# Chunk inverse of a gated delta rule: from seven groups of tiled products per chunk to four that span two chunks

## The edit

The 64 chunks' inverse keeps its algebra but is laid out in four bursts per chunk over two chunks. GpSimd and ScalarE form a second decay matrix (tB, EB), and VectorE writes M in both orientations from the scores product (MT slots 0 and 1), so n0's transposing products go. Burst 1 squares chunk s's matrix and runs the fifth level of chunk s-1; burst 2 runs level 2 of chunk s and the last factor of chunk s-1; bursts 3 and 4 run levels 3 and 4, and burst 4 also brings the first factor of chunk s+1 into place. kk joins burst 2, z1 burst 3, z5 burst 4. Instead of by costs, the pieces are placed by position: every attention block but the last ends in a burst and has two or three more, evenly spaced, inside. The masks grow from five to seven, and the gate stage writes one more kind of row to HBM.

```diff
-UNITS = (("n0", "z1"), ("l1",), ("z2",), ("l2",), ("z3",), ("l3",), ("z4",), ("l4",), ("l5", "kk"), ("l6", "z5"))
+UNITS = ("b1", "z4", "b2", "b3", "z2", "b4", "z3")
+WITHIN = {"z4": 0.3, "z2": 0.6, "z3": 0.6}
+def half_step_of_units(NCH, NBLK, HB):
+    n = 4 * NCH + 7
+    ends = [n * (b + 1) // (NBLK - 1) for b in range(NBLK - 1)]
+    burst = []
+    for b in range(NBLK - 1):
+        k = ends[b] - len(burst)
+        burst += [b * HB + (i + 1) * HB // k - 1 for i in range(k)]
...
+            def product(slot, weights, moving):
+                for e in range(2):
+                    for rows, cols, h in quads(e):
+                        i = pe.matmul(XY[cols, h, slot], weights(rows, h), moving(rows, h), start=True, stop=True)
+                return i
+            def level(k):
+                w, ni = W[k % 2], NI[k % 2]
+                product(0, lambda r, h: w[r, h, 2], lambda r, h: w[r, h, 0])
+                product(2, lambda r, h: w[r, h, 0], lambda r, h: w[r, h, 2])
+                return product(1, lambda r, h: ni[r, h], lambda r, h: w[r, h, 1])
+            def burst1(s):
...
+                if s < NCH:
+                    product(0, lambda r, h: MT[r, h, 1], lambda r, h: MT[r, h, 0])
+                    i = product(2, lambda r, h: MT[r, h, 0], lambda r, h: MT[r, h, 1])
+                if s >= 1:
+                    product(3, lambda r, h: W[0][r, h, 0], lambda r, h: W[0][r, h, 2])
+                    i = product(1, lambda r, h: NI[0][r, h], lambda r, h: W[0][r, h, 1])
+                i.then_inc(p_b1, 1)
+            def burst2(s):
...
+                    i = level(1)
...
+                    i = product(3, lambda r, h: NI5[r, h], lambda r, h: X5[r, h])
-            def n0(s):
...
-                for pairs in PAIRS:
-                    for pair in pairs:
-                        for p, h in pair:
-                            i = pe.matmul(XY[half(p), h, 2], W[0][half(p), h, 0], msk[half(p), 0, :], start=True, stop=True)
-                i.then_inc(p_n0, 1)
+            def burst3(s):
...
+                level(2).then_inc(p_b3, 1)
+            def burst4(s):
...
+                    i = level(3)
...
+                    i = product(3, lambda r, h: NIT[r, h], eye_of)
+                i.then_inc(p_b4, 1)
@@ VectorE
             def kk(cc):
...
-                dve.tensor_tensor(slots(W[0][:, :, 0]), byslot(ZQ[:, :, 1]), byslot(EA[cc % 2][:]), ALU.mult).then_inc(v_a0, 1)
+                dve.tensor_tensor(MT[:, :, 0], ZQ[:, :, 1], EA[:], ALU.mult).then_inc(v_a0, 1)
+                dve.wait_ge(e_b, cc + 1)
+                dve.scalar_tensor_tensor(out=MT[:, :, 1], in0=ZQ[:, :, 1], scalar=-1.0, in1=EB[:],
+                                         op0=ALU.mult, op1=ALU.mult).then_inc(v_a0, 1)
...
+            def with_eye(cc):
+                dve.wait_ge(v_a0, 2 * (cc + 1))
+                dve.tensor_tensor(NIT[:], MT[:, :, 1], eye, ALU.add).then_inc(v_nt, 1)
@@ GpSimd
-                pool.tensor_tensor(BS[:], msk[:, 2 + 2 * ph:3 + 2 * ph, :].to_broadcast([128, 4, 64]), col(c.BETA, cc, 64), ALU.mult).then_inc(g_bs, 1)
...
+                    pool.wait_ge(e_b, cc)
+                pool.tensor_tensor(tB[:], col(c.GC, cc, 64), GR[:, 1], ALU.subtract).then_inc(g_t, 1)
...
+                pool.tensor_tensor(tB[:], tB[:], mskb[:, ph:ph + 1, :].to_broadcast([128, 4, 64]), ALU.add).then_inc(g_t, 1)
@@ ScalarE
-                act.activation(out=EI[cc % 2][:], in_=tE[:], func=AF.Exp).then_inc(e_i, 1)
+                act.activation(out=EI[:], in_=tE[:], func=AF.Exp).then_inc(e_i, 1)
+                act.activation(out=EB[:], in_=tB[:], func=AF.Exp).then_inc(e_b, 1)
@@ placing on every engine
-                for k in range(pieces(hh)):
+                for k in range(due[hh]):
                     next(delta, None)
```

More of the change, by code:

```diff
@@ L1 @@
+import collections
 import contextlib
-import itertools
 import math
@@ L631, in gate_pe @@
                           start=True, stop=True).then_inc(gt_mm, 1)
+            pe.wait_ge(gt_b, 2)
+            for ph in range(2):
+                pe.matmul(ps[0:NT * 4, 7, hs(2 + ph)], Gt[:, ph].rearrange("p m h -> p (m h)"), c.cst[:, 2 + ph, :],
+                          start=True, stop=False)
+                pe.matmul(ps[0:NT * 4, 7, hs(2 + ph)], gab[:, 1, ph].rearrange("p m h -> p (m h)"), c.cst[:, 0, :],
+                          start=False, stop=True).then_inc(gt_mm, 1)
         def gate_act():
@@ L679, in gate_sp @@
         def gate_sp():
[L680 to L684, removed]
+            sp.wait_ge(gt_ev, 3)
+            for ph in range(2):
+                for dst, src in ((c.gr_s[ph, :, 0], grow[0:NT * 4, 0, ph]), (c.gr_s[ph, :, 1], growb[0:NT * 4, ph]),
+                                 (c.eg_s[ph], grow[0:NT * 4, 1, ph])):
+                    sp.dma_start(out=dst.rearrange("q m (h i) -> (m h) q i", h=4),
+                                 in_=src.rearrange("p (q i) -> p q i", q=2)).then_inc(gt_out, 16)
         def pe_program():
@@ L947, in stage_proj @@
         c.nc.all_engine_barrier()
-UNITS = (("n0", "z1"), ("l1",), ("z2",), ("l2",), ("z3",), ("l3",), ("z4",), ("l4",), ("l5", "kk"), ("l6", "z5"))
[L953 to L976, removed]
+UNITS = ("b1", "z4", "b2", "b3", "z2", "b4", "z3")
[7 more added lines that the diff above has]
+        burst += [b * HB + (i + 1) * HB // k - 1 for i in range(k)]
+    units, q = [], 0
+    for s in range(-1, NCH + 1):
+        for u in UNITS:
+            if u in WITHIN:
+                last, nxt = burst[max(q - 1, 0)], burst[min(q, n - 1)]
+                units.append(last + int(WITHIN[u] * (nxt - last)))
+            elif s == -1 and u == "b1":
+                units.append(burst[0])
+            else:
+                units.append(burst[q])
+                q += 1
+    return units
 def stage_main(c):
@@ L993, in stage_main @@
         BQ = [T("BQ%d" % i, [128, 2, 8, 64], BF16) for i in range(3)]
-        GR = [T("GR%d" % i, [128, 4, 64], F32) for i in range(2)]
+        GR = T("GR", [128, 2, 4, 64], F32)
         EG = [T("EG%d" % i, [128, 2, 4, 64], F32) for i in range(2)]
         tE = T("tE", [128, 4, 64], F32)
-        BS = T("BS", [128, 4, 64], F32)
-        EI = [T("EI%d" % i, [128, 4, 64], F32) for i in range(2)]
-        EA = [T("EA%d" % i, [128, 4, 64], F32) for i in range(2)]
+        mskb = T("mskb", [128, 2, 64], F32)
+        tB = T("tB", [128, 4, 64], F32)
+        EI = T("EI", [128, 4, 64], F32)
+        EA = T("EA", [128, 4, 64], F32)
+        EB = T("EB", [128, 4, 64], F32)
         KV = [T("KV%d" % i, [128, 8, 128], BF16) for i in range(3)]
@@ L1026, in stage_main @@
         y_out = [S("y_out0"), S("y_out1")]
-        d_bq, d_gr, d_eg = [S("d_bq%d" % i) for i in range(3)], [S("d_gr0"), S("d_gr1")], [S("d_eg0"), S("d_eg1")]
+        d_bq, d_gr, d_eg = [S("d_bq%d" % i) for i in range(3)], S("d_gr"), [S("d_eg0"), S("d_eg1")]
         d_kv = [S("d_kv%d" % i) for i in range(3)]
         d_y = [S("d_y0"), S("d_y1")]
[L1030 to L1034, removed]
+        p_kk, p_z1, p_z2, p_z3, p_z4, p_z5 = (S("p_" + n) for n in ("kk", "z1", "z2", "z3", "z4", "z5"))
+        p_b1, p_b2, p_b3, p_b4 = (S("p_" + n) for n in ("b1", "b2", "b3", "b4"))
+        v_a0, v_in, v_nt, v_x1, v_f, v_z, v_vn, v_sb, v_st, v_o, v_ss, v_yb = (
+            S("v_" + n) for n in ("a0", "in", "nt", "x1", "f", "z", "vn", "sb", "st", "o", "ss", "yb"))
+        v_l = {k: S("v_l%d" % k) for k in range(1, 6)}
+        d_msk, e_i, e_b, e_rn = S("d_msk"), S("e_i"), S("e_b"), S("e_rn")
         g_t, g_bs, g_ea, g_kq, g_ktl, g_sp, g_sq = (S("g_" + n) for n in ("t", "bs", "ea", "kq", "ktl", "sp", "sq"))
@@ L1080, in load_gr @@
                 ph, m = mix(cc)
-                if cc >= 2:
-                    sp.wait_ge(g_t, 2 * (cc - 2) + 1)
+                if cc >= 1:
+                    sp.wait_ge(g_t, 4 * (cc - 1) + 2)
                 for p in range(2):
-                    sp.dma_start(out=GR[cc % 2][half(p)].rearrange("p h i -> p (h i)"),
-                                 in_=c.grow_s[0, ph, p, m:m + 1, :].to_broadcast([64, 256])).then_inc(d_gr[cc % 2], 16)
+                    sp.dma_start(out=GR[half(p)].rearrange("p k h i -> p k (h i)"),
+                                 in_=c.gr_s[ph, p, :, m, :].unsqueeze(0).to_broadcast([64, 2, 256])).then_inc(d_gr, 16)
             def load_eg(cc):
@@ L1104, in delta_sp @@
             load_kv(0)
+            load_bq(1)
+            load_eg(0)
+            load_kv(1)
             load_gr(1)
[L1106 to L1123, removed]
+            for s in range(-1, NCH + 2):
+                for u in UNITS:
+                    if s >= 0:
+                        if u == "b1" and s + 1 < NCH:
+                            load_eg(s + 1)
+                        if u == "z4" and s + 2 < NCH:
+                            load_bq(s + 2)
+                        if u == "z2" and s + 2 < NCH:
+                            load_gr(s + 2)
+                        if u == "z3" and s + 2 < NCH:
```

(234 more changed lines are left out.)

95 lines of the change are left out of this document (45 added, 50 removed).

## The computation

```python
# per layer; SEQ 4096, D_MODEL 1024, 8 attention heads over 2 kv heads, 4 delta heads, head width 128
h = rms_norm(x, norm_pre); proj = h @ w_in          # one projection of width 5648
y_a = softmax(q k^T / sqrt(128)) v                  # bidirectional attention, 128-query blocks
# gated delta rule, chunks of 64, forward and backward direction, 4 heads each:
lower = where(strict, (k*beta) @ k^T * decay, 0)    # 64 x 64
t_mat = lower + I
u, w  = solve(t_mat, [v*beta, k*beta*exp(g)])       # the inverse of a unit triangular matrix
# scan over the 64 chunks:
v_new = u - w @ state
o     = q_head @ state + (q k^T * decay) @ v_new
state = state*decay_c + k_tail^T @ v_new
y_b = rms_norm(o_fwd + o_bwd);  y_m = cross_attention(mq, mem)
x + rms_norm((concat(y_a, y_b, y_m) * silu(z)) @ w_out)
```

## The kernel as it stood

| what | value |
|---|---|
| times of three runs | 2719.34, 2731.28, 2880.5 us |
| span of the profiled execution, slowest core | 2726.2 us |
| spans of the eight cores in it | 2672.3 to 2726.2 us |
| TensorE busy, whole span | 2541.2 us (93%) |
| VectorE / ScalarE / GpSimd busy, whole span | 1650.6 (61%) / 1722.4 (63%) / 1019.7 us (37%) |
| from 1200 to 1400 us, inside the main stage: TensorE, VectorE, ScalarE, GpSimd busy | 192.08, 122.94, 151.50, 85.83 us of 200 |
| L1272, VectorE adds the identity, 128x256 | 424 ns each, 256 of them |
| L1273, VectorE copies three slots, 128x768 | 948 ns each, 256 of them |
| L1571, ScalarE's exponential of an attention step, 128x384 | 1113.4 us busy, 502 ns each, 2752 of them |

### One profiled run, no edit

One profiled execution on the slowest core, in us unless ns is written; L12 is line 12 of the kernel. 1 busy time (PEld: TensorE's weight loads), 2 busy tenths in 40 slices (PEclk: granted clock), 3 DMA queues, 4 the chain that ended last, 5 costly groups with the idle time before them and its releaser, 6 DMA issues. The chain is left out here.

```text
span 2726.2 us, 96773 instructions; the slowest of 8 cores (2672.3 to 2726.2 us)
## 1 busy us (share of the span) xinstructions
PE 2541.2 (93%) x35998; PEld 1696.4 (62%) x35998; DVE 1650.6 (61%) x2648; ACT 1722.4 (63%) x4021; POOL 1019.7 (37%) x970
## 2 busy tenths in 40 slices
PE   4899799999999889999999999999999999987998
PEld 2455344564444367777777777777777777774554
DVE  4788577625777546656556566666666666663454
ACT  4677598723444367777777776777777777761221
POOL 5777645312110134444444444344444444430000
PEclk9888899999999989999999999999999999998999
DMA  7654424425113432322323223222222222418883
GB/s 209 190 136 104 112 44 101 108 56 180 65 67 103 105 86 57 84 57 56 83 53 85 51 55 54 54 59 62 59 60 60 61 61 61 97 21 278 286 275 121
DMA packets 310324, 266.80 MB, mean 98 GB/s; under 512 B 162256, under 2 KB 273760, under 8 KB 309616
## 3 DMA queue, kind: packets, MB, share of 16 engines
q1 hardware_dynamic: 295872, 207.54, 31.1%
q0 software_dynamic: 14000, 53.07, 5.8%
HBM read 180.57 MB, written 79.95 MB: 96 GB/s over the span
## 5 line engine op out<-in xcount | busy, mean ns | idle before, releaser
L1571 ACT ACTIVATE sb_pT<-ps 128x384 bf16<-128x384 f32 (+1 forms) x2752 | 1113.4, 502 | 359.5 <-PE ps L1541 358.2
L1558 PE MATMUL ps<-sb_arena,sb_pT 128*128 128x129 bf16 x8192 | 913.2, 221 | 19.9 <-DVE sb_yq L1598 13.0
L1541 PE MATMUL ps<-sb_qt,sb_arena 128*128 128x384 bf16 (+1 forms) x2752 | 899.0, 328 | 18.6 <-DMA sb_qt<-qT_s 7.2
L1558 PEld LDWEIGHTS ps<-sb_arena,sb_pT 128*128 128x128 bf16 x8192 | 689.1, 98 | 202.3 <-issue 30.3
L1485 POOL TENSOR_TENSOR sb_Sp<-sb_St,sb_EDC 128x512 f32<-128x512 f32 x126 | 140.4, 1115 | 715.6 <-DVE sb_St L1299 715.6
L1541 PEld LDWEIGHTS ps<-sb_qt,sb_arena 128*128 128x128 bf16 x2752 | 268.9, 98 | 51.1 <-issue 21.3
L1272 DVE TENSOR_TENSOR sb_NI<-ps,sb_msk 128x256 f32<-128x256 f32 x256 | 108.4, 424 | 222.6 <-PE ps L1171 222.1
L1273 DVE COPY sb_W<-ps 128x768 f32<-128x768 f32 x256 | 242.7, 948 | 0.0
L774 PE MATMUL ps<-sb_hT,sb_wbf 128*128 128x512 bf16 x1024 | 237.4, 379 | 2.2 <-DVE sb_fst L931 2.2
L1167 PE MATMUL ps<-sb_W 64*64 64x64 f32 x5120 | 192.1, 221 | 14.2 <-issue 8.5
L706 PE MATMUL ps<-sb_hT,sb_wbf 128*128 128x512 bf16 x768 | 185.9, 386 | 15.1 <-PEq L103 11.6
(11 more groups left out here) (216 smaller groups left out, 4172.0 us busy)
## 6 DMA issues: line engine op xcount, KB each, us to landing
sb_xt<-x SPq DMA_DIRECT2D x64, 512.0 KB, 5.3
sb_arena<-w_in POOLq DMA_DIRECT2D x10, 2048.0 KB, 11.8
szT_s<-sb_fst SPq DMA_DIRECT2D x128, 128.0 KB, 1.8
sb_BQ<-qk_s SPq DMA_DIRECT2D x128, 128.0 KB, 4.6
sb_KV<-kv_s SPq DMA_DIRECT2D x128, 128.0 KB, 2.9
sb_EG<-grow_s SPq DMA_DIRECT2D x128, 128.0 KB, 4.8
sb_sz<-szT_s SPq DMA_DIRECT2D x32, 512.0 KB, 9.9
out<-sb_yt POOLq DMA_DIRECT2D x32, 512.0 KB, 7.1
```

The costliest lines, as they stand in the source:

```text
L1541: pe.matmul(ps[:, hh % 4, 0:w * 128], kT[g][:, n * 128:(n + 1) * 128], qt[b % 2][:, 0:w * 128], start=True, stop=True).then_inc(a_s, 1)
L1558: i = pe.matmul(acc(a), pT[hh % NP][:, hs(a)], vp[g][:, kt, 0:129], start=(kt == 0 and a == 0), stop=(kt == NT - 1 and a == w - 1))
L1571: act.activation(out=pT[hh % NP][:, 0:w], in_=ps[:, hh % 4, 0:w], func=AF.Exp, scale=SCALE).then_inc(a_p, 1)
```

## A guess before measuring

TensorE was taken to bound the main stage (busy 192 of 200 us); 65 us from removed work plus 13 us of waits, less 2 or 3 us, made about 75 us saved: likeliest 2656 us, range 2610 to 2715.

## Measured

The changed kernel takes 1.05 times as long as the kernel before, 95% interval 1.0411 to 1.0588. The profiled execution took 2868.47 us with a span of 2866.9 us on its slowest core, where before it was 2726.2 us. All eight cores are slower alike, 2811.9 to 2866.9 us against 2672.3 to 2726.2 us.

The account below looks back on a forecast made before the run.

Parts of the forecast that it names:

- the saving per chunk on TensorE: TensorE, main stage: three level entries (0.78 us) and n0's records (0.23 us) go, 1.0 us a chunk, 65 us for 64 chunks.
- fewer waits for VectorE: TensorE's idling on VectorE, before L1163 and on yq at block ends: perhaps half comes back, 0.2 us a step, 13 us.
- GpSimd and ScalarE two and one; all three have room: Operations added per chunk: VectorE about one (0.42 us), GpSimd two, ScalarE one; all three engines were said to have room.
- The rival: After burst 2 VectorE's over 3 us of work delays z1; TensorE and ScalarE's queue stop some 2 us a step: 2795 us; slower 0.08.

## Afterwards

### Why the prediction was wrong

**The cause.** The kernel is 5% slower because the rows of the decay matrices (GR) are loaded too late, and ScalarE, which works in order, then holds attention's exponentials behind the decay's. With that one load moved to the start of the step the changed kernel took 2687 us and not 2868, and TensorE's wait for ScalarE was 2.9 us and not 142.7 in 1350 us. With the load left late and ScalarE's two decay exponentials placed one burst later it took 0.997 of before. With the late load alone put into the old kernel that one took 3116 us in one run, where without it it took 2724.

**Right: the saving per chunk on TensorE.** The forecast was 1.0 us a chunk: three of seven entries into tiled products at 0.26 us each, and the transposing products at 0.23 us. From the starts in the traces, on one core and at the full clock, the median cost of everything that a chunk puts between attention steps was 4 x 0.954 + 1.064 + 1.075 + 1.051 + 3 x 0.223 = 7.68 us before. After it is 1.186 + 1.531 + 1.472 + 1.772 + 2 x 0.223 + 0.31 = 6.72 us. That is 0.96 us less, 61 us for 64 chunks. The medians of the kernel that came out slow and of the one with the load moved to the start of the step agree within 0.01 us, but for the last burst of a chunk. Its 1.772 us are its price at full clock; in the slow kernel only 25 of 54 on the slowest core run so, the others fall at least in part at the lower clock, and the median of all is 2.76 us.

**Right in kind, too small: fewer waits for VectorE.** The forecast was 13 us over the stage. Measured, 30.2 us of waits became 4.6 us in 1350 us of it, or 6.3 us with the load moved to the start of the step.

**The step that failed: "GpSimd and ScalarE two and one; all three have room".** These are the operations that the change adds to the two engines in each chunk; the sum gave them no cost and no wait. Measured, TensorE's waits for ScalarE grew by 159 us in the main stage. It was not the operations but the arrival of their data: with the load moved to the start of the step all of them are still there, and these waits are 10 us. Room was read from busy shares, 48 us idle of 200 on ScalarE. The idle time is no protection when an engine in order waits for another's data in the middle of the work that bounds the kernel. What had to be asked was when the data of that one exponential arrives. The change to SyncE's program answered it: the load of GR went from a step ahead with two buffers to the very unit at which its result is needed, with one buffer. From issue to landing each of its two transfers takes 4.7 us, GpSimd then some 3 us, and SyncE itself may come to it only after it has stored an attention block. TensorE's four scores of lead are used up after some 1.3 us (4 steps of 0.33).

**The rival was close, its chance was not.** The slower way that was forecast put the load on VectorE behind the second burst and named late GpSimd decays in passing, with 2 us a step and 2795 us, at a chance of 0.08. The real wait is 134.1 us in the 54 steps of 1350 us, 2.5 us a step, through the load and GpSimd and not VectorE. That 2 us is near 2.5 is luck, as it was priced for another path.

**The sum as it came out, main stage (means of the eight cores, read over the whole stage): 1501.0 to 1656.2 us, +155.** Waits for ScalarE went from 7.5 to 166.4 us (+159), waits for VectorE from 38.0 to 6.2 (-32), waits with no releaser from 22.5 to 41.2 (+19), and the sequence gives -61. The clock is the rest. TensorE worked 26 us at the lower level before and 170 us after, and at half speed half of the difference is lost, +72. These parts make +157. Outside the main stage the cores became 11 us quicker. The Trainium skill, page "TensorE: Matmul & The Clock Gate", section "What's actually happening", says that the gate follows how busy the engine has lately been. The trace agrees: after 5.90 us of standing the attention step went from 0.33 to 0.60 us until the full level came back. No term of the forecast had a clock in it.

**What the forecast would have missed even with the load moved to the start of the step.** The main stage then gains 23 us (1501.6 to 1478.8 us, medians of the cores), though the sequence gives 61 and VectorE's waits another 24. Some 40 us go back to waits of TensorE for which the profile names no releaser (22.5 to 62.3 us in the whole stage, 16.5 to 56.6 in 1350 us of it), about 7 to the clock (14 us more at half speed), and the rest, some 15 us, is not accounted for. Of TensorE's time in gaps over 0.4 us nearly nine tenths (52.1 of 58.9 us) ends 1.1 to 1.7 us after a 16 KB packet of TensorE's instruction queue has landed, so most of these waits are for instructions. With a quarter of the data loads left out as well they fall to 32.3 us, so that the loads are part of it; why the kernel with bursts has more of them than the kernel before is open. The Trainium skill, page "Runtime: NRT & Kernel Launch", section "Instruction fetch mechanics", states that an engine's instructions come in blocks of 16 KiB by a DMA queue of its own, and calls the cost of crossing a block mostly hidden. The packets of 16 KB here agree with the first; on the second this kernel differs: with the load moved to the start of the step a core has 52.1 us in 1350 us in gaps that end just behind such a block.

### What to carry to other kernels

When a side task shares an in-order engine with the work that sets the pace, check for each of its instructions when the input's load is issued, behind what it is queued, and how many us it needs; a busy share does not answer that. A change that drops a buffer or moves a load closer to its use deserves its own line in the sum. And the longer waits are paid twice, once standing and once at the lower clock: here that happened after one of 5.90 us and not after one of 2.31 us.

### What the runs showed of the hardware

- TensorE can stop in the middle of a burst of products, with no wait in the program there: for 2.65 us and, at the longest, 7.17 us. It resumed 1.35 and 1.33 us after a 16 KB packet of its instruction queue had landed, and 39 of 41 such stops on one core came at the same four places in a count of its instructions modulo 256.
- Leaving out 256 KB of data loads in a step of some 23 us cut TensorE's waits without a releaser, in 1350 us, by 24 us in the kernel with bursts and by 13 us in the kernel before. The kernel before became 1.35% faster by it (interval 0.63 to 2.06%), though TensorE had no wait there for those loads or for GpSimd, which uses them.
- One load whose two transfers took 2.9 us each, late in every step, cost 14% in a kernel whose ScalarE has a quarter of its time free.
